# Half-token z tiles, and the attention gate's projection moved into the attention units, in a hybrid decoder step

## The chip, the core and the metric

The kernel runs on one core of one Trainium2 chip. The metric is the device time of one execution in microseconds (us). The engines are named as in the profile: PE is TensorE's matmuls and PEld its weight loads, DVE is VectorE, ACT is ScalarE, POOL is GpSimd, SP is the engine that issues most of the loads. They run side by side, each works through its own list in order, and they meet through semaphores: an instruction may wait until a semaphore has reached a count, and raises another one when it is done.

## The reference, cut to what matters

One layer of a decoder for 512 prompt tokens and 64 sample tokens, D = 1024. One projection of the normed input gives everything; the parts of it that the change touches are z (2048 columns) and `gate_attn` (1024 columns).

```python
h = rms_norm(x, lw['norm_mix_w'])
z, xbc, dt_raw, q, k, v, gate_ssm, gate_attn = split_in_proj(h @ lw['w_in'])
y_ssm, ... = mamba_branch(z, xbc, dt_raw, ...)   # y * silu(z), normed in groups, @ w_ssm_out
o = swa_prompt(q, k, v, sinks) / swa_sample(...) # sliding window attention with sinks
y_attn = o @ lw['w_attn_out']
merged = sigmoid(gate_ssm) * y_ssm + sigmoid(gate_attn) * y_attn
x = x + merged @ lw['w_out']
x = x + peer_ffn(rms_norm(x, lw['norm_ffn_w']), ...)
```

## The kernel before, in words

All 576 tokens (T) lie along the free axis; a weight tile is 128 output columns by 1024 inputs. `project` multiplies one tile: 8 slices of the inputs (k), three products of split operands (high by high, high by low, low by high), and two halves of 288 tokens (HT), so 48 matmuls of 128x288 into two PSUM banks. Before that, ACT copies the raw tile to its high part (`high`, line 1249) as soon as the tile two before it is projected, and POOL subtracts to get the low part (`low`, line 591); two raw and two split slots alternate. `tile_done` counts projected tiles, `split_ready` split ones, and `slot_used` says that a PSUM slot (two banks, two slots) was read.

The program is written out by hand, and the order on each engine is the order of the code. The stages that matter, in order of time:

- **The z stage.** The scan over the sample tokens goes in 8 groups. In each, PE does a small unit (`unit_sample`) and two z tiles (`project_z`); between slices of a z tile it puts small matmuls of the scan, `past_part` (line 812) in one tile and `new_part` (line 826) in the other. ACT's `z_tile` waits for the whole tile, copies the next weights, and applies Silu to both halves into `TMP` (line 1360); the next z tile waits for both Silus, since all z tiles go to the same two banks, PS[2] and PS[3].
- **The q, k, v projections**, 12 tiles.
- **The attention units.** 16 units of prompt (4 chunks by 4 key heads) and 4 of sample, UA = 20. Unit u: PE computes `scores` (line 937), DVE's `front` adds the mask and finds the maxima (1977 to 1957), ACT's `weights` takes four exponentials (1421, 1423), DVE's `back` normalises (1991 to 1994), PE's `turn` transposes the weights (954), ACT's `take` copies them out of PSUM (1433, 1434), PE's `values` multiplies with v (979), and DVE's `take` splits the result to `o_hi`, `o_lo`. The order per engine is staggered: PE does turn(u), scores(u+2), values(u); ACT take(u), weights(u+2); DVE back(u+1), now and then take, front(u+2).
- **The attention output stage.** For each of 8 tiles m PE projects a gate tile and an output tile, then sums the squares of one group of z (`group_sums`, line 1001, with the squares from ACT's `z_square`). ACT applies Sigmoid to the gate in PSUM (1213) and a square root to the sums (`z_std`, 1464); DVE multiplies output by gate (`att`) and norms the group (`yn`, 2039 to 2049).
- Then the SSM output, the output projection and the expert part, which the change leaves alone.

Of the kernel before, what the change touches and what calls it, by code (L numbers as in the profile page):

```python
# [46 lines left out]
UA = UNITS + SB // 2  # L47
PU = CHUNKS * NG
# [15 lines left out]
N_ATT = N_QKV + 12  # L64
N_SSM = N_ATT + 2 * KD
# [25 lines left out]
P_SSM = P_ATT + 2 * KD  # L91
# [103 lines left out]
def build(nc, xT, wt, pu, pv, consts, params, subk, conv_in, ropes, amask, smask, s_in, kct, kc, vc,  # L195
# [3 lines left out]
    act_dram = nc.dram_tensor("activations", [ET, P, DT], F32).ap()  # L199
    v_tiles = pv.rearrange("(i p) c -> i p c", p=P)  # L200

    ctx = ExitStack()
    with ctx:
# [197 lines left out]
        s0_in = [sem(f"s0_in{i}") for i in range(8)]  # L401
        s0_out = [sem(f"s0_out{i}") for i in range(8)]
# [4 lines left out]
        g_in = [sem(f"g_in{i}") for i in range(4)]  # L407
        act_in = [sem(f"act_in{i}") for i in range(4)]
# [41 lines left out]

        zs_ready, yz_ready, zsq_ready, zsq_used, zstd, yn_done = [
            sem(n) for n in ("zs_ready", "yz_ready", "zsq_ready", "zsq_used", "zstd", "yn_done")]
        merged = sem("merged")

# [13 lines left out]
        def _(sp):  # L468
# [28 lines left out]
            def load_states(v):  # L497
                sp.dma_start(S0[v % 8][:, :, :].rearrange("p b c -> p (b c)"), s_in[v, :, :])\
                    .then_inc(s0_in[v % 8], 16)
# [24 lines left out]
            for v in range(2 * NG):  # L524
                if v % 2 == 0:
# [4 lines left out]
                    .then_inc(s0_out[v % 8], 16)  # L530
# [4 lines left out]
                if 1 <= v <= 8:  # L535
                    sp.wait_ge(s0_out[v - 1], 16)
                    load_states(v + 7)
# [3 lines left out]
            with sp.Fori((N_QKV + 5) // 2 + 1, (N_ATT + 3) // 2) as i:  # L541
                for k in range(2):
                    n = Idx(k, i, 2)
                    load(n, dram(wt, n.v))
            load(Idx(N_ATT + 3), dram(wt, N_ATT + 3))
# [11 lines left out]
            load(Idx(N_ATT + 4), dram(wt, N_ATT + 4))  # L557
            with sp.Fori((N_ATT + 5) // 2, N_V // 2) as i:
# [113 lines left out]
        def _(pe):  # L672
# [131 lines left out]
            def past_part(g, i):  # L804
# [5 lines left out]
                if b == 0:  # L810
                    pe.wait_ge(s0_in[v % 8], 16 * (v // 8 + 1))
# [19 lines left out]
            def project_z(m, past=None, new=None):  # L831
# [4 lines left out]
                if m:  # L836
                    pe.wait_ge(zs_ready, m)
                for k in range(KD):
                    for i, (w, x) in enumerate(((whi, HH), (whi, HL), (wlo, HH))):
                        for h in range(2):  # L840
                            mm = pe.matmul(PS[2 + h][:, 0:HT], w[slot][:, k, :], x[:, k, h * HT:(h + 1) * HT],  # L841
                                           start=k == 0 and i == 0, stop=k == KD - 1 and i == 2)
                        if i == 2 and k == KD - 1:
                            mm.then_inc(tile_done, 1)
                    if k % 2:
                        for j in range(2 * k - 2, 2 * k + 2):
                            if past is not None:
                                past_part(past, j)
                            if new is not None:
                                new_part(new, j)  # L850
# [37 lines left out]
            pe.wait_ge(zs_ready, CI)  # L888
# [69 lines left out]
            def values(u):  # L958
                n, g = divmod(u, AKV)
                pe.wait_ge(pt_copied, u + 1)  # L960
                if u >= UNITS:
                    v = u - UNITS
                    pe.wait_ge(o_done, 7 + v)
                    for k in range(2):
                        for g in range(AKV):
                            a, o, q = 64 * (g % 2), 64 * k + 32 * (g // 2), P * k + 32 * g
                            out = PS[6 + v % 2][a:a + 64, o:o + 32]
# [6 lines left out]
                if n and g % 2 == 0:  # L974

                    pe.wait_ge(o_done, n * 2 + g // 2 - 1)
                a = 64 * (g % 2)
                for half in range(2):
                    mm = pe.matmul(PS[6 + g // 2][a:a + 64, :], VK[:, n + half, g * DH:(g + 1) * DH],
                                   PT[:, half, :], start=half == 0, stop=half == 1)  # L980
                mm.then_inc(pv_ready, 1)


# [3 lines left out]
            for u in range(UA):  # L987
                turn(u)
# [16 lines left out]
            def att_pair(i, first=False):  # L1005
                project(Idx(N_ATT, i, 2), Idx(P_ATT, i, 2), HH, HL)
                if first:
                    pe.wait_ge(o_done, UNITS // 2 + SB // 2)
                project(Idx(N_ATT + 1, i, 2), Idx(P_ATT + 1, i, 2), OH, OL)
                group_sums(i, first=first)  # L1010

            att_pair(0, first=True)
            with pe.Fori(1, KD) as i:
                att_pair(i)
# [194 lines left out]
        def _(act):  # L1209
# [172 lines left out]
            for w in range(8):  # L1382
                act.wait_ge(s0_out[w], 32)
# [75 lines left out]
            def z_std(g, first=False):  # L1459
                act.wait_ge(zsq_used, g * 2 + 2)  # L1460
                if not first:
                    act.wait_ge(yn_done, g)
# [7 lines left out]
            p1 = Idx(P_ATT + 1)  # L1470
            for k in range(2):
                z_square(0, k, first=True)
            for k in range(2):
                gate(Idx(N_ATT + 2 * k), Idx(P_ATT + 2 * k), k, 2)
                z_std(k, first=k == 0)
                for j in range(2):
                    z_square(k + 1, j)
            def att_gates(i, last=False):
                for k in range(2):
                    gate(Idx(N_ATT + 2 * k, i, 4), Idx(P_ATT + 2 * k, i, 4), k, 2,  # L1480
                         slot_used[p1.par], i * 2 + (k + p1.half - 1))
                    z_std(i * 2 + k)
                    if not (last and k):
                        for j in range(2):
                            z_square(i * 2 + (k + 1), j)

            with act.Fori(1, KD // 2 - 1) as i:
                att_gates(i)
            att_gates(KD // 2 - 1, last=True)
            act.wait_ge(slot_used[p1.par], p1.half + KD)  # L1490
# [1003 lines left out]
```

## Time and profile before

| what | value |
|---|---|
| median of 3 runs | 2732.56 us (2730.21 to 2738.29) |
| the profiled execution | 2728.41 us, span 2726.5 us |
| mean granted TensorE clock | 0.952 |
| busy shares of the span | PE 92%, PEld 84%, DVE 67%, ACT 39%, POOL 35% |

The span runs from the first to the last instruction; what lies around it is 1.9 us here. The granted clock is a share of the full 2.4 GHz, so 0.50 stands for the lower level, 1.2 GHz.

### The profile page before, as it was taken

Reading aid. Unit: us, or ns where it says so; the run is one execution under the profiler, and the core shown is the slowest. Engines: PE = TensorE matmul, PEld = TensorE weight load, DVE = VectorE, ACT = ScalarE, POOL = GpSimd, SP = SyncE. Lnnn points to the kernel's source line nnn. Section 1 sums busy time; section 2 is a strip of 40 time slices with the busy share of each in tenths; the row PEclk is TensorE's granted clock in tenths of the full one; section 3 lists DMA queues with packets and bytes.
Section 4 is the critical chain, followed back from the end, with each engine's and each line's share of the span. In section 5 each row is a group of like instructions: output and inputs, shape, how many; then the busy total and the mean of one; then the engine's idle time right before and its main releaser. Section 6 shows DMA issues by size and latency. Waiting matters only on the chain.

```text
span 2726.5 us, 44874 instructions
## 1 busy us (share of the span) xinstructions
PE 2513.6 (92%) x14952; PEld 2298.8 (84%) x14952; DVE 1835.6 (67%) x3407; ACT 1069.4 (39%) x2038; POOL 949.8 (35%) x542
## 2 busy tenths in 40 slices
PE   6999779999779999989999899989998999999997
PEld 5998568889438999979989788888898999999996
DVE  5755853333664742148899988879556888888887
ACT  3454752226343522123333478778232222222222
POOL 1333443223001333323455565656332222222221
PEclk8999998899788999989999999999999999999998
DMA  3222243322101222213334477887989999999994
GB/s 130 77 77 86 81 140 110 112 94 100 45 1 38 70 78 85 104 61 115 131 131 145 163 271 277 291 313 278 328 310 312 313 310 310 307 311 311 309 310 160
DMA packets 264993, 490.32 MB, mean 180 GB/s; under 512 B 137248, under 2 KB 172832, under 8 KB 263712
## 3 DMA queue, kind: packets, MB, share of 16 engines
q1 hardware_dynamic: 70256, 225.34, 23.8%
q10 hardware_dynamic: 157776, 129.51, 14.6%
q0 software_dynamic: 36864, 134.23, 14.1%
q8 instruction: 53, 0.87, 0.1%
q14 instruction: 44, 0.36, 0.0%
HBM read 417.59 MB, written 73.39 MB: 180 GB/s over the span
## 4 chain that ended last, share of the span: by engine, by line
PE 45%; issue 34%; POOL 7%; ACT 5%; DVE 4%; DMA 3%; ACTq 1%; DVEq 0%; POOLq 0%; SPq 0%
PE ps L1163 22%; PE ps L1062 7%; POOL wlo L591 7%; PE ps L685 7%; PE ps L841 5%; DMA row<-pu,row_idx 2%; PE ps L826 1%; PE ps L1133 1%; ACT rinv L1578 1%; DMA raw<-wt 1%; DVE seg L1830 1%; ACT g_block L1597 1%; ACT whi L1249 1%; PE ps L812 1%; ACT onehot_i L1582 1%
## 5 line engine op out<-in xcount | busy, mean ns | idle before, releaser
L1249 ACT ACTIVATE whi<-raw 128x1024 fp32r<-128x1024 f32 x373 | 394.9, 1059 | 1421.2 <-PE ps L1163 465.1
L591 POOL TENSOR_TENSOR wlo<-raw,whi 128x1024 fp32r<-128x1024 f32 x215 | 546.5, 2542 | 1056.0 <-ACT whi L1249 1055.7
L1062 PE MATMUL ps<-h_hi,whi 128*128 128x448 f32 x1024 | 382.6, 374 | 16.9 <-POOL wlo L591 11.5
L1062 PE MATMUL ps<-h_lo,whi 128*128 128x448 f32 x1024 | 378.6, 370 | 0.0
L1062 PE MATMUL ps<-h_hi,wlo 128*128 128x448 f32 x1024 | 378.6, 370 | 0.0
L1163 PE MATMUL ps<-act_hi,whi 128*128 128x448 f32 x1000 | 366.1, 366 | 7.3 <-DVE act_lo L1692 7.3
L1163 PE MATMUL ps<-act_lo,whi 128*128 128x448 f32 x1000 | 365.8, 366 | 0.0
L1163 PE MATMUL ps<-act_hi,wlo 128*128 128x448 f32 x1000 | 365.8, 366 | 0.0
L598 POOL DMA_INDIRECT row<-pv,row_idx x128 | 153.6, 1200 | 479.5 <-DVE row_acc L2288 469.0
L2281 DVE TENSOR_TENSOR wlo<-raw,whi 128x1024 fp32r<-128x1024 f32 x158 | 193.7, 1226 | 138.1 <-ACT whi L1249 131.9
L685 PE MATMUL ps<-h_hi,whi 128*128 128x288 f32 x1104 | 246.1, 305 | 28.7 <-DVE h_lo L1692 22.0
L685 PE MATMUL ps<-h_lo,whi 128*128 128x288 f32 x1104 | 240.7, 300 | 0.0
L685 PE MATMUL ps<-h_hi,wlo 128*128 128x288 f32 x1104 | 240.5, 300 | 0.0
L1062 PEld LDWEIGHTS ps<-h_hi,whi 128*128 128x128 f32 x1024 | 195.3, 191 | 36.1 <-POOL wlo L591 12.3
L685 PEld LDWEIGHTS ps<-h_hi,whi 128*128 128x128 f32 x1104 | 181.8, 193 | 36.4 <-issue 15.4
L2257 DVE SCALAR_TENSOR_TENSOR row<-row,h_rows 128x1024 f32<-128x1024 f32 x128 | 181.0, 1443 | 45.2 <-DMA row<-pu,row_idx 45.1
L1062 PEld LDWEIGHTS ps<-h_hi,wlo 128*128 128x128 f32 x1024 | 194.9, 190 | 17.0
L1062 PEld LDWEIGHTS ps<-h_lo,whi 128*128 128x128 f32 x1024 | 195.2, 191 | 16.4
L598 POOL DMA_INDIRECT row<-pu,row_idx x128 | 160.2, 1251 | 138.4 <-DVE row L2257 113.9
L1163 PEld LDWEIGHTS ps<-act_hi,whi 128*128 128x128 f32 x1000 | 188.3, 188 | 22.6 <-issue 7.6
L1163 PEld LDWEIGHTS ps<-act_lo,whi 128*128 128x128 f32 x1000 | 188.4, 188 | 14.9
L1163 PEld LDWEIGHTS ps<-act_hi,wlo 128*128 128x128 f32 x1000 | 188.2, 188 | 14.9
(321 smaller groups left out, 4615.0 us busy)
## 6 DMA issues: line engine op xcount, KB each, us to landing
raw<-wt SPq DMA_DIRECT2D x245, 512.0 KB, 3.2
raw<-pv SPq DMA_DIRECT2D x128, 512.0 KB, 6.0
activations<-tmp ACTq DMA_DIRECT2D x128, 224.0 KB, 2.6
gates_dense<-g_block ACTq DMA_DIRECT2D x7, 4096.0 KB, 14.8
g_tile<-gates_dense ACTq DMA_DIRECT2D x128, 224.0 KB, 5.2
gelu<-activations ACTq DMA_DIRECT2D x128, 224.0 KB, 5.7
a_cum_rows<-decay_sums SPq DMA_DIRECT2D x32, 256.0 KB, 3.2
state_s<-s_in SPq DMA_DIRECT2D x16, 512.0 KB, 4.8
```

The costliest lines, as they stand in the source:

```text
L591: pool.tensor_tensor(lo, raw[n.par][:, :], hi.bitcast(F32), ALU.subtract).then_inc(split_ready, 1)
L598: pool.indirect_dma_start(GR[g % RING][:, :], None, table[:, :], bass.IndirectOffsetOnAxis(ap=IDX[:, s:s + 1], axis=0))\
L685: mm = pe.matmul(PS[2 * p.par + h][:, 0:HT], w[slot][:, k, :], x[:, k0 + k + (l0 if x is xl else 0), h * HT:(h + 1) * HT], start=first and ...
L812: mm = pe.matmul(bank(PU + g)[:, lo:lo + SL], S0[v % 8][:, b, :], UBS[:, NG + g, SL * b:SL * (b + 1)], start=True, stop=True)
L826: mm = pe.matmul(PS[(7, 1)[half]][:, b * P:(b + 1) * P], BMS[g % 2][0:NS, 4 * half + b, :], XDD[0:NS, (2 * g + w) * P:(2 * g + w + 1) * P] ...
L841: mm = pe.matmul(PS[2 + h][:, 0:HT], w[slot][:, k, :], x[:, k, h * HT:(h + 1) * HT], start=k == 0 and i == 0, stop=k == KD - 1 and i == 2)
L1062: mm = pe.matmul(PS[2 * p.par][:, 0:DT], w[slot][:, k, :], x[:, k, 0:DT], start=k == 0 and w is whi and x is HH, stop=k == KD - 1 and w is ...
L1133: mm = pe.matmul(out, OJ[k][:, q, :], AI[k][:, q, :], start=True, stop=True)
L1163: mm = pe.matmul(PS[d][:, 0:DT], w[s][:, d, :], x[b][:, :], start=first and w is whi and x is ACH, stop=False)
L1249: act.activation(whi[slot][:, :, :].rearrange("p k c -> p (k c)"), raw[slot][:, :], ACT.Copy)\
L2257: dve.scalar_tensor_tensor(row[:, :], row[:, :], 1.0, HS[:, :], ALU.mult, ALU.mult, accum_out=dot).then_inc(row_used, 1)
L2281: dve.tensor_tensor(lo, raw[slot][:, :], hi.bitcast(F32), ALU.subtract).then_inc(split_ready, 1)
```

## The change

It has three parts and a few renamings.

1. **z tiles by halves.** `project_z` does all 24 matmuls of the first half of the tokens, then those of the second; each half raises a semaphore (`z_half`, `tile_done`), ACT's Silu follows each half, and a half waits only for the Silu of the same half of the tile before. ACT copies the next weights after the Silus, no longer ahead of them.
2. **The gate's projection moves into the attention units.** The weights are reordered to 8 gate tiles and then 8 output tiles. From unit 4 (GA_AT) on, PE does half a gate tile (24 matmuls into PS[7]) ahead of turn(u); ACT copies it to SBUF and stores it to DRAM (`store_gate`); all attention values go to PS[6] alone.
3. **The attention output stage** projects the 8 output tiles alone, with a `group_sums` between each two; ACT loads the gate tiles back (`gate_back`) and applies Sigmoid in SBUF.

```diff
@@ project_z
-                if m:
-                    pe.wait_ge(zs_ready, m)
-                for k in range(KD):
-                    for i, (w, x) in enumerate(((whi, HH), (whi, HL), (wlo, HH))):
-                        for h in range(2):
+                for h in range(2):
+                    if m:
+                        pe.wait_ge(zs_ready, 2 * m + h - 1)
+                    for k in range(KD):
+                        for i, (w, x) in enumerate(((whi, HH), (whi, HL), (wlo, HH))):
                             mm = pe.matmul(PS[2 + h][:, 0:HT], w[slot][:, k, :], x[:, k, h * HT:(h + 1) * HT],
                                            start=k == 0 and i == 0, stop=k == KD - 1 and i == 2)
...
+            def gate_half(u):
+
+                m, h = divmod(u - GA_AT, 2)
+                n = Idx(N_GA + m)
+                slot = slot_of(n)
+                pe.wait_ge(split_ready, n.v + 1)
+                if u > GA_AT:
+                    pe.wait_ge(ga_used, u - GA_AT)
+                for k in range(KD):
+                    for w, x in ((whi, HH), (whi, HL), (wlo, HH)):
+                        mm = pe.matmul(PS[7][:, 0:HT], w[slot][:, k, :], x[:, k, h * HT:(h + 1) * HT],
+                                       start=k == 0 and w is whi and x is HH, stop=k == KD - 1 and w is wlo)
+                mm.then_inc((ga_half, tile_done)[h], 1)
...
             for u in range(UA):
+                if u >= GA_AT:
+                    gate_half(u)
                 turn(u)
                 if u < UA - 2:
                     scores(u + 2)
...
+            group_sums(0, first=True)
+            pe.wait_ge(o_done, UNITS // 2 + SB // 2)
+            for k in range(2):
+                project(Idx(N_ATT + k), Idx(P_ATT + k), OH, OL)
+                group_sums(k + 1)
...
             def z_tile(m):
-                high(Idx(N_Z + m + 2))
                 if m >= 2:
                     act.wait_ge(yz_ready, m - 1)
                 for h in range(2):
-                    ins = act.activation(TMP[m % 2][:, h * HT:(h + 1) * HT], PS[2 + h][:, 0:HT], ACT.Silu)
-                ins.then_inc(zs_ready, 1)
+                    act.wait_ge((z_half, tile_done)[h], (m, N_Z + m)[h] + 1)
+                    act.activation(TMP[m % 2][:, h * HT:(h + 1) * HT], PS[2 + h][:, 0:HT], ACT.Silu)\
+                        .then_inc(zs_ready, 1)
+                high(Idx(N_Z + m + 2))
...
+            def store_gate(u):
+
+                m, h = divmod(u - GA_AT, 2)
+                act.wait_ge((ga_half, tile_done)[h], (m, N_GA + m)[h] + 1)
+                if m:
+                    act.wait_ge(ga_out[h], 16 * m)
+                cut = RINV[:, h * HT:(h + 1) * HT]
+                act.activation(cut, PS[7][:, 0:HT], ACT.Copy).then_inc(ga_used, 1)
+                act.wait_ge(ga_used, u - GA_AT + 1)
+                act.dma_start(ga_dram[m, :, h * HT:(h + 1) * HT], cut).then_inc(ga_out[h], 16)
+                if h:
+                    high(Idx(N_GA + m + 2))
+
             for u in range(UA):
                 take(u)
                 if u < UA - 2:
                     weights(u + 2)
+                if u >= GA_AT:
+                    store_gate(u)
...
+            def att_gate(n, p, i, k, last=False):
+                m = i * 2 + k
+                act.wait_ge(ga_back[k], i * 16 + 16)
+                act.activation(TMP[k][:, :], TMP[k][:, :], ACT.Sigmoid).then_inc(sig_ready, 1)
+                high(plus(n, 2))
+                z_std(m, first=isinstance(m, int) and m == 0)
+                if not (last and k):
+                    for j in range(2):
+                        z_square(m + 1, j)
+                act.wait_ge(slot_used[p.par], p.half + 1)
+                if not last:
+                    gate_back(m + 2, k)
```

On ACT, in the z stage, these are the rows of the first z tiles before: `whi` is the copy of the weights, `tmp` the Silu, `seg` the decays of the scan.

```order
L1249 ACTIVATE whi_52<-raw_50 128x1024 [waits raw_in1,tile_done]
L1360 ACT_TABLE_LOAD
L1360 ACTIVATE tmp_73<-ps 128x288 x2
L1336 ACTIVATE seg_107<-a_cum_rows_108,a_cum 64x64 [waits y_ready,abc_in0]
L1336 ACTIVATE seg_107<-a_cum_rows_108,a_cum 64x64 x3
L1340 ACT_TABLE_LOAD
```

And the same place of the change:

```order
L1385 ACT_TABLE_LOAD
L1385 ACTIVATE tmp_73<-ps 128x288 [waits z_half]
L1385 ACTIVATE tmp_73<-ps 128x288 [waits tile_done]
L1274 ACTIVATE whi_52<-raw_50 128x1024 [waits raw_in1,tile_done]
L1361 ACTIVATE seg_107<-a_cum_rows_108,a_cum 64x64 [waits y_ready,abc_in0]
L1361 ACTIVATE seg_107<-a_cum_rows_108,a_cum 64x64 x3
L1365 ACT_TABLE_LOAD
```

The first Silu now waits for half a tile, and the copy of the weights stands behind both Silus.

On PE, in an attention unit of the change, behind the 24 matmuls of a gate half (L960 is turn, L943 scores, L985 values, L1000 the next gate half):

```order
L960 MATMUL ps<-consts_sb,scores_155 128x128 [waits pt_copied,p_ready]
L960 MATMUL ps<-consts_sb,scores_155 128x128 x7
L943 MATMUL ps<-k_pad,q 128x256 [waits sc_used]
L943 MATMUL ps<-k_pad,q 128x256 x3
L985 MATMUL ps<-p_turned,v_tok 64x512 [waits o_done,pt_copied]
L985 MATMUL ps<-p_turned,v_tok 64x512
L1000 MATMUL ps<-h_hi,whi_51 128x288 [waits ga_used,split_ready]
```

Before, the row behind values is the next turn; now the next turn, scores and values stand behind the gate half, which waits for `ga_used`, ACT's copy of the half before it.

On ACT, in the same units of the change (L1459 and L1460 are take, L1447 and L1449 weights, L1471 the copy that raises `ga_used`, L1473 the store to DRAM):

```order
L1459 ACTIVATE p_turned<-ps 128x512 [waits pv_ready,pt_ready]
L1460 ACTIVATE p_turned<-ps 128x512
L1447 ACTIVATE scores_155,att_small_157<-scores_155,att_small_157 128x256 [waits m_ready]
L1447 ACTIVATE scores_155,att_small_157<-scores_155,att_small_157 128x256 x3
L1449 ACTIVATE att_small_157<-att_small_157 128x4
L1471 ACTIVATE rinv<-ps 128x288 [waits ga_out0,ga_half]
L1473 DMA gate_att_raw<-rinv 128x288 [waits ga_used]
```

The copy of the gate half stands behind the exponentials of unit u+2, which wait for DVE's maxima (`m_ready`); before, take and weights of the next unit followed each other.

On ACT, in the attention output stage before, for one tile (L1213 is the Sigmoid, L1464 the root, L1457 the squares for the next group):

```order
L1249 ACTIVATE whi_52<-raw_50 128x1024 [waits raw_in1,tile_done]
L1213 ACT_TABLE_LOAD
L1213 ACTIVATE tmp_74<-ps 128x288 x2
L1249 ACTIVATE whi_51<-raw_49 128x1024 [waits raw_in0,tile_done]
L1464 ACT_TABLE_LOAD [waits yn_done]
L1464 ACTIVATE rinv<-ps,params_sb 128x288 [waits zsq_used]
L1464 ACTIVATE rinv<-ps,params_sb 128x288
L1457 ACTIVATE sqz_165<-u_x 128x576 [waits zsq_used]
L1457 ACTIVATE sqz_166<-u_x 128x576 [waits zsq_used]
```

And of the change, for one tile:

```order
L1521 ACT_TABLE_LOAD
L1521 ACTIVATE tmp_74<-tmp_74 128x576 [waits ga_back1]
L1274 ACTIVATE whi_51<-raw_49 128x1024 [waits raw_in0,tile_done]
L1505 ACT_TABLE_LOAD [waits y_scaled]
L1505 ACTIVATE rinv<-ps,params_sb 128x288 [waits zsq_used]
L1505 ACTIVATE rinv<-ps,params_sb 128x288
L1498 ACTIVATE sqz_165<-u_x 128x576 [waits zsq_used]
L1498 ACTIVATE sqz_166<-u_x 128x576 [waits zsq_used]
L1516 DMA tmp_74<-gate_att_raw 128x576 [waits slot_used0]
```

In both the root and the squares of the next group stand behind a copy of weights that waits for a projected tile (`tile_done`); before, PE had two more tiles to project ahead of the next sums, and now it has none.

## Rows read from the trace of the kernel before

**Rows 1.** Stretches: length, busy PE, PEld, DVE, ACT, POOL (x), granted clock, DMA, GB/s.

```profile
385.60:601.40 215.80, 196.50 (x1371) 183.07 (x1370) 75.58 (x105) 56.70 (x100) 67.91 (x33) 0.91 0.30 107
699.00:817.10 118.10, 95.52 (x368) 49.58 (x369) 76.27 (x161) 48.64 (x171) 0.00 (x0) 0.80 0.01 1
817.10:843.00 25.90, 24.43 (x212) 19.54 (x212) 8.72 (x29) 5.88 (x20) 0.00 (x0) 0.70 0.01 1
843.00:961.20 118.20, 118.20 (x832) 114.84 (x831) 75.21 (x65) 56.86 (x76) 37.58 (x16) 0.99 0.20 67
```

**Rows 2.** Waits in the z stage: us in total, times, longest.

```profile
PE ps L841 <- ACT tmp L1360: 18.6, 12, 2.2
```

**Rows 3.** Timeline of the z stage: start, length, instruction, idle before and releaser.

```profile
446.42 0.54 PE L841 MATMUL ps<-h_hi,whi 128*128 128x288 f32 x2
...
452.18 0.63 PE L751 MATMUL ps<-consts_sb,u_x 128*64 128x128 f32 x4
...
453.11 0.53 PE L841 MATMUL ps<-h_hi,whi 128*128 128x288 f32 x2
...
463.12 0.33 PE L778 MATMUL ps<-u_bc_sample 128*64 128x64 f32 x2
465.66 0.58 PE L841 MATMUL ps<-h_hi,whi 128*128 128x288 f32 x2 [2.21 <-ACT tmp L1360]
...
464.81 0.71 ACT L1360 ACTIVATE tmp<-ps 128x288 f32<-128x288 f32 x2
```

**Rows 4.** Timeline of one attention unit of the prompt, PE, DVE and ACT.

```profile
748.14 1.93 PE L979 MATMUL ps<-p_turned,v_tok 128*64 128x512 f32 x4
...
749.78 1.28 DVE L1977 TENSOR_TENSOR scores<-ps,mask_prompt 128x512 f32<-128x512 f32 x2
...
750.00 1.09 PE L954 MATMUL ps<-consts_sb,scores 128*128 128x128 f32 x8
...
751.02 1.99 PE L937 MATMUL ps<-k_pad,q 64*128 64x256 f32 x8
...
752.88 0.51 ACT L1421 ACTIVATE scores<-scores,att_small 128x256 f32<-128x256 f32 x1 [5.04 <-DVE att_small L1957]
...
755.08 0.16 DVE L1991 TENSOR_TENSOR att_small<-att_small 128x4 f32<-128x4 f32 x1 [2.24 <-ACT att_small L1423]
...
756.06 3.61 PE L979 MATMUL ps<-p_turned,v_tok 128*64 128x512 f32 x4 [3.05 <-ACT p_turned L1434]
```

**Rows 5.** PE around that wait: length, busy (x), granted clock, DMA share, GB/s.

```profile
753.00:756.00 3.00, 0.01 (x1) 1.00 0.01 3
756.00:759.40 3.40, 3.34 (x4) 0.51 0.00 0
759.40:762.00 2.60, 2.60 (x15) 0.99 0.00 0
```

**Rows 6.** Timeline, front and exponentials of a sample unit.

```profile
809.91 0.61 DVE L1966 TENSOR_TENSOR scores<-ps,mask_sample 128x192 f32<-128x192 f32 x2
...
811.68 0.45 ACT L1416 ACTIVATE scores<-scores,att_small 128x192 f32<-128x192 f32 x1 [3.71 <-DVE att_small L1957]
...
812.57 0.19 ACT L1418 ACTIVATE att_small<-att_small 128x2 f32<-128x2 f32 x1
```

**Rows 7.** Timeline of the attention output stage: two group sums, and ACT behind the second.

```profile
900.37 2.10 PE L1001 MATMUL ps<-sqz,ones 128*128 128x288 f32 x8
...
915.09 2.10 PE L1001 MATMUL ps<-sqz,ones 128*128 128x288 f32 x8
...
916.47 1.28 ACT L1464 ACT_TABLE_LOAD   x1
...
917.76 0.89 ACT L1464 ACTIVATE rinv<-ps,params_sb 128x288 f32<-128x288 f32 x2
918.54 1.26 ACT L1457 ACTIVATE sqz<-u_x 128x576 f32 x2
```

**Rows 8.** Groups in 845 to 965 us: busy us, mean ns, idle before.

```profile
L1249 ACT ACTIVATE whi<-raw 128x1024 fp32r<-128x1024 f32 x16 | 17.0, 1060 | 66.2 <-PE ps L685 66.2
```

More of the change, by code:

```diff
@@ L400, in build @@
         x_again = [sem(f"x_again{i}") for i in range(2)]
-        s0_in = [sem(f"s0_in{i}") for i in range(8)]
-        s0_out = [sem(f"s0_out{i}") for i in range(8)]
+        s0_moved = [sem(f"s0_moved{i}") for i in range(8)]
         abc_in = [sem(f"abc_in{i}") for i in range(4)]
@@ L406, in build @@
         cache_in = [sem(f"cache_in{i}") for i in range(SB // 2)]
-        g_in = [sem(f"g_in{i}") for i in range(4)]
-        act_in = [sem(f"act_in{i}") for i in range(4)]
+        gated_in = [sem(f"gated_in{i}") for i in range(4)]
         v_in = [sem(f"v_in{i}") for i in range(4)]
@@ L453, in build @@
         merged = sem("merged")
+        y_scaled = sem("y_scaled")
+        ga_half, ga_used, sig_ready = [sem(n) for n in ("ga_half", "ga_used", "sig_ready")]
+        ga_out = [sem(f"ga_out{i}") for i in range(2)]
+        ga_back = [sem(f"ga_back{i}") for i in range(2)]
         score_ready, score_copied, head_done = [
@@ L556, in _ @@
                 sp.dma_start(vw_s[b, WIN - SL:WIN, :], VK[rows, NC, :]).then_inc(stored, 16)
-            load(Idx(N_ATT + 4), dram(wt, N_ATT + 4))
-            with sp.Fori((N_ATT + 5) // 2, N_V // 2) as i:
+            load(Idx(N_GA + 4), dram(wt, N_GA + 4))
+            with sp.Fori((N_GA + 5) // 2, N_V // 2) as i:
                 for k in range(2):
@@ L835, in project_z @@
                 pe.wait_ge(split_ready, n.v + 1)
-                if m:
-                    pe.wait_ge(zs_ready, m)
-                for k in range(KD):
-                    for i, (w, x) in enumerate(((whi, HH), (whi, HL), (wlo, HH))):
-                        for h in range(2):
+                for h in range(2):
[3 more added lines that the diff above has]
+                        for i, (w, x) in enumerate(((whi, HH), (whi, HL), (wlo, HH))):
                             mm = pe.matmul(PS[2 + h][:, 0:HT], w[slot][:, k, :], x[:, k, h * HT:(h + 1) * HT],
                                            start=k == 0 and i == 0, stop=k == KD - 1 and i == 2)
[L843 to L850, printed above, removed]
+                        if k == KD - 1:
+                            mm.then_inc((z_half, tile_done)[h], 1)
+                        if k % 4 == 3:
+                            for j in range(8 * h + k - 3, 8 * h + k + 1):
+                                if past is not None:
+                                    past_part(past, j)
+                                if new is not None:
+                                    new_part(new, j)
             def unit_sample(g):
@@ L1003, in group_sums @@
                     mm.then_inc(zsq_used, 1)
[L1005 to L1014, printed above, removed]
+            group_sums(0, first=True)
[3 more added lines that the diff above has]
+                group_sums(k + 1)
+            with pe.Fori(1, KD // 2 - 1) as i:
+                for k in range(2):
+                    project(Idx(N_ATT + k, i, 2), Idx(P_ATT + k, i, 2), OH, OL)
+                    group_sums(i * 2 + (k + 1))
+            for k in range(2):
+                project(Idx(N_ATT + KD - 2 + k), Idx(P_ATT + KD - 2 + k), OH, OL)
+                if k == 0:
+                    group_sums(KD - 1)
             with pe.Fori(0, KD // 2) as i:
@@ L1469, in _, with gate_back @@
             act.wait_ge(yz_ready, CI)
-            p1 = Idx(P_ATT + 1)
+            act.wait_ge(pv_ready, UA)
+            for h in range(2):
+                act.wait_ge(ga_out[h], 16 * KD)
+            def gate_back(m, k):
+                act.dma_start(TMP[k][:, :], dram(ga_dram, m)).then_inc(ga_back[k], 16)
+            def att_gate(n, p, i, k, last=False):
[10 more added lines that the diff above has]
+                    gate_back(m + 2, k)
+            for k in range(2):
+                gate_back(k, k)
             for k in range(2):
@@ L1473, in _ @@
             for k in range(2):
[L1474 to L1478, printed above, removed]
-                for k in range(2):
[L1480 to L1490, printed above, removed]
+                att_gate(Idx(N_ATT + k), Idx(P_ATT + k), 0, k)
+            with act.Fori(1, KD // 2 - 1) as i:
+                for k in range(2):
+                    att_gate(Idx(N_ATT + k, i, 2), Idx(P_ATT + k, i, 2), i, k)
+            for k in range(2):
+                att_gate(Idx(N_ATT + KD - 2 + k), Idx(P_ATT + KD - 2 + k), KD // 2 - 1, k, last=True)
             for k in range(2):
@@ L2066, in _ @@
                 with dve.Fori(first, last) as i:
-                    own.enter(i, first, 14)
+                    own.enter(i, first, 12)
                     att_pair(i, half)
@@ L2399 @@
     t = [tile(win, o_dt)] + tiles(win, o_x, CX) + tiles(win, o_z, CI) + tiles(wq, 0, KD) + tiles(win, o_k, 2) + tiles(win, o_v, 2)
-    for m in range(KD):
-        t += [tile(win, o_ga + m * P), tile(wa, m * P)]
+    t += tiles(win, o_ga, KD) + tiles(wa, 0, KD)
     for m in range(KD):
```

65 lines of the change are left out of this document (36 added, 29 removed).

## The prediction

> **What bounds the kernel now.** I read the stages first, by stretch, then in each stage what PE waits for, then the timeline of one round of it. PE is busy nearly all the time, so a stage is worth what PE loses in it: to waits, or to the lower clock that follows them.
>
> The z stage takes 215.8 us at a mean granted clock of 0.91 [rows 1]. PE waits there for ACT's Silu, 12 times and 18.6 us in all [rows 2]; the timeline shows why: the Silus of both halves come after the whole tile and the copy of weights, and PE, which needs both banks again, stands for 2.21 us [rows 3].
>
> The prompt units of the attention take 118.1 us for 16, 7.4 us each, at a clock of 0.80 [rows 1]. Here the bound is not PE but a chain between two engines: DVE's front from 749.78 to 752.88, 3.1 us, ACT's exponentials to 755.08, 2.2 us, DVE's back, and round again; ACT idled 5.04 us for DVE's maxima and DVE then 2.24 us for ACT [rows 4]. PE fits its 4.9 us a unit beside that (turn 1.0, scores 2.0, values 1.9 [rows 4]) and waits in between.
>
> The attention output stage takes 118.2 us with PE busy throughout at a clock of 0.99 [rows 1]: PE-bound.
>
> **z by halves.** At full clock, half of a tile with new parts runs from 446.42 to 452.18, so the tile is 11.5 us; the small unit takes 0.93 us, to 453.11; the tile with past parts 10.0 us, to 463.12, and 0.33 us of scores [rows 3]. That is 22.8 us a group, 8 groups make 182 us against 215.8: 33 us less. 18.6 us of them are the waits, the rest the clock behind them. The number of matmuls and of weight loads stays the same. The wait goes because the Silu of half 0 runs under half 1, some 5 us, and costs ACT 0.36 us (half of 0.71) and perhaps a table load; nothing on DVE or POOL is late by it, since they are busy 35 and 31% of the stage [rows 1]. The copy of weights that moves behind the Silus is due a whole tile later. Bounds: 0 if another wait takes its place, 36 us; I take 33.
>
> **Half a gate tile in each unit from 4 on.** A tile costs (900.37 to 915.09, less 2.1 for the sums) / 2 = 6.3 us [rows 7], a half 3.2 us. What matters is the new wait. Gate half u+1 waits for ACT's copy of half u; that copy stands behind the exponentials of unit u+2; those wait for DVE's front of unit u+2; that waits for scores(u+2); and scores(u+2) stand on PE behind gate half u and turn(u). So the units, which had overlapped, become one loop: half 3.2, turn 1.0, scores to their end 2.0, front 3.1, exponentials 2.2 [rows 4], copy 0.4 [rows 3], and an estimated 0.2 for handing over (the rows follow each other within 0.05): 12.1 us. Queued behind the waiting half on PE are turn, scores and values, so take and the next maxima are late too; DVE's back and ACT's take have room in the loop.
>
> PE works 8.1 us of that round and stands 4.0. After a wait of 3.05 us [rows 4] the granted clock was 0.51 over the next 3.4 us [rows 5], half speed, which cost 1.7 us of work. So I take 13.8 us a round; bounds are 12.1 (clock stays) and 17.3 (all PE work at half speed, as values 3.61 us against 1.93 [rows 4]). Ten rounds, 4 to 13: 10 x (13.8 - 7.4) = 64 us. Rounds 14 and 15 wait for a sample unit's front, 1.8 us, and exponentials, 1.1 us [rows 6]: about 10.9 us, so 7 us for both. The four sample units have PE on their path; each takes 3.2 us more, 13 us. Sum: 84 us more, bounds 62 and 135. The copies and stores on ACT (0.4 us, an issue, and every second unit 1.06 us for weights [rows 8]) lie in ACT's waits; weights arrive in time, since a tile lasts two units.
>
> The Trainium skill (Perfetto Trace Analysis, Optimizing Tensor Performance, Matmuls) advises that independent groups of matmuls rotate through different PSUM banks, so that emptying one overlaps the next. All gate halves here share one bank, against that advice. Read alone, it would charge only the copy of each half, 16 x 0.6 = 10 us on top of the PE work; no run shows that yet, and by the order of ACT's list the wait is for all that stands ahead of the copy, hence 84.
>
> **The attention output stage.** Eight gate projections leave it, 8 x 6.3 = 50 us of PE work. But the sums for tile m+1 now stand right behind projection m, and need squares that ACT makes after the copy of weights that waits for projection m. So behind each projection PE waits: copy 1.06 us [rows 8], table load 1.28, root 0.89, squares 1.26 [rows 7], with handing over 4.7 us; then sums 2.1 and projection 6.3: 13.1 us. A wait of 4.7 us costs clock as above: 14.8 us. Seven such rounds are 104 us; the head (load the gates back, two squares, sums, first projection) some 12 us. 116 against 118: 2 us less. DVE's 75.21 us of work [rows 1] is 9.4 us a tile, below that. Bounds: 101 us (clock stays), 169 us (always half speed). The last norm ends some 13 us behind projection 7, and two projections of the next stage, 12.8 us, cover it. Sigmoid and the loads back run under the next projection; without that cover they would add 2 us of Sigmoid and table load and one transfer per tile.
>
> **Sum.** The profiled execution took 2728.4 us (span 2726.5). 2728.4 - 33 + 84 - 2 = 2777, 49 us more. The median of the runs, 2732.6, is 4 us above that execution, so I forecast a median of 2780 us, 1.8% slower. Alone, this case has 2762 to 2802. Under 0.3%, 8 us, this kernel's timing cannot tell a change from none.
>
> **Rivals**, all as medians.
>
> - *The clock holds in both loops.* 12.1 and 13.1 us a round: +62 for the units, -17 for the output stage, -33: 2744. For it: the clock falls late, it was still 1.00 while PE stood from 753 to 756. Against: 0.51 behind that wait [rows 5]. Chance 0.10.
> - *The interleaving works; faster.* If the copy of a gate half is served before the next half is due, so that PE alone sets the round, units take 8.1 us instead of 7.4 (12 x 0.7 = 8), sample units 13 more, the output stage is DVE's 9.4 us a tile (-40), z -33: 2681. It decides at one point: the copy would have to end before DVE's next front begins. For it: PE idles in the units and is the bound in the output stage [rows 1]. Against: the order of ACT's list. Chance 0.09. The Trainium skill (Perfetto Trace Analysis, Optimization Strategy) says that interleaving regimes with different bounds may help; this rival is what that would give.
> - *z gains little*, 9 us or so, since ACT or DVE waits anew: 2804. Against: both are under 36% busy there. Chance 0.10.
> - *The lower clock all through both loops*: +135, +50, -33: 2885. For it: clock 0.70 in the sample units [rows 1]. Chance 0.05.
>
> **Chances.** My forecast has 0.66. The range 2742 to 2816 takes in the first and the third rival and leaves out some 0.16. Faster by over 0.3% comes from the interleaving and a little from the first: 0.10; within 0.3%: 0.05; slower: 0.85.
>
> **What would show it.** Right: no wait of PE for Silu in the z stage, its clock near 1.0, its length near 182 us; rounds of 13 to 14.5 us in the units, with PE's first gate matmul waiting about 4 us for ACT's copy each time; in the output stage a wait of 4 to 5 us for squares ahead of each sum. Wrong: rounds of 8 to 9 us, or group sums that start right behind a projection, or DVE as the last to be waited for.

## The result and the profile after

The changed kernel takes 2774.61 us (median of 4 runs, 2771.18 to 2775.28) against 2731.39 us for the kernel before, run beside it (4 runs, 2728.76 to 2738.29): ratio 1.0144, 95% interval 1.0121 to 1.0167, so 43 us slower. The forecast was 2780. The profiled execution spans 2773.5 us, 47.0 more than before, at a mean clock of 0.953.

I measure stages from the start of one matmul to the start of another, the same ones in both kernels: z from its first to its last matmul, the units from the first transposition to the last values, the output stage from there to its last projection matmul. "To units" holds the q, k, v projections; "rest" is all behind the output stage, "ahead" all before z.

| us | ahead | z | to units | units | output stage | rest | span |
|---|---|---|---|---|---|---|---|
| before | 385.6 | 213.8 | 99.6 | 142.9 | 117.2 | 1767.4 | 2726.5 |
| after | 384.8 | 178.1 | 100.8 | 220.1 | 120.2 | 1769.5 | 2773.5 |
| difference | -0.8 | -35.7 | +1.2 | +77.2 | +3.0 | +2.1 | +47.0 |
| forecast | 0 | -33 | 0 | +84 | -2 | 0 | +49 |

The stretches of the three stages after the change, with the columns of [rows 1]; z reaches here to the first matmul behind it, as there, and the ends of the others differ a little from the table's:

```profile
384.80:564.20 179.40, 179.40 (x1371) 168.38 (x1370) 77.28 (x106) 55.93 (x99) 67.81 (x32) 0.99 0.36 129
663.70:883.80 220.10, 172.95 (x960) 132.32 (x960) 85.51 (x187) 68.16 (x213) 18.29 (x8) 0.85 0.08 29
888.00:1004.50 116.50, 84.67 (x449) 74.73 (x448) 59.28 (x63) 44.85 (x58) 16.39 (x7) 0.84 0.15 48
```

In z, PE is now busy all the time, at a clock of 0.99 (0.91 before). In the output stage the opposite came about: PE was busy for all of its 118.2 us before, and now stands for 31.8 of 116.5, and its clock falls from 0.99 to 0.84. Two waits of PE head the list of waits (us in total, times, longest), and both are new; the wait for Silu of [rows 2] is gone. A third new one is small: values, which all go to one bank now, wait for DVE's `take`.

```profile
PE ps L1000 <- ACT rinv L1471: 40.8, 12, 3.9
PE ps L1023 <- ACT sqz L1498: 34.3, 8, 4.6
PE ps L985 <- DVE o_lo L2065: 4.2, 2, 3.8
```

The z stage after, timeline of ACT: the Silu (L1385) now runs once per half tile, behind the half that it reads.

```profile
439.74 0.41 ACT L1385 ACTIVATE tmp<-ps 128x288 f32<-128x288 f32 x1 [5.29 <-PE ps L847]
...
451.00 0.41 ACT L1385 ACTIVATE tmp<-ps 128x288 f32<-128x288 f32 x1 [3.24 <-PE ps L847]
451.31 1.05 ACT L1274 ACTIVATE whi<-raw 128x1024 fp32r<-128x1024 f32 x1
...
462.45 0.41 ACT L1385 ACTIVATE tmp<-ps 128x288 f32<-128x288 f32 x1 [5.29 <-PE ps L847]
```

From 439.74 to 462.45 is one group of two tiles and a small unit: 22.7 us. ACT waits for PE, not PE for ACT.

One attention unit after, timeline of PE, DVE and ACT (L1000 gate half, L960 turn, L943 scores, L985 values, L2028 DVE's front, L1447 exponentials, L1471 the copy of the gate half):

```profile
733.17 0.58 PE L1000 MATMUL ps<-h_hi,whi 128*128 128x288 f32 x1 [3.89 <-ACT rinv L1471]
...
738.69 1.04 PE L960 MATMUL ps<-consts_sb,scores 128*128 128x128 f32 x8
739.66 1.99 PE L943 MATMUL ps<-k_pad,q 64*128 64x256 f32 x8
741.58 1.93 PE L985 MATMUL ps<-p_turned,v_tok 128*64 128x512 f32 x4
...
741.69 1.29 DVE L2028 TENSOR_TENSOR scores<-ps,mask_prompt 128x512 f32<-128x512 f32 x2 [7.29 <-PE ps L943]
...
744.79 0.51 ACT L1447 ACTIVATE scores<-scores,att_small 128x256 f32<-128x256 f32 x1 [3.94 <-DVE att_small L2008]
...
746.87 0.39 ACT L1471 ACTIVATE rinv<-ps 128x288 f32<-128x288 f32 x1
...
747.40 0.37 PE L1000 MATMUL ps<-h_hi,whi 128*128 128x288 f32 x1 [3.89 <-ACT rinv L1471]
```

This is the loop that the prediction described, each link released by the one before it: half and turn, scores, front from 741.69 to 744.79, exponentials to 746.87, copy, next half. PE's gate matmuls had been done at 738.69; their copy began 8.2 us later. The clock in the same round (length, busy PE, ..., clock behind POOL's column):

```profile
729.30:733.10 3.80, 0.00 (x0) 0.00 (x0) 1.46 (x6) 2.46 (x10) 0.00 (x0) 0.77 0.00 0
733.10:738.10 5.00, 4.93 (x20) 4.96 (x21) 1.26 (x2) 0.00 (x0) 0.00 (x0) 0.50 0.09 30
738.30:743.50 5.20, 5.20 (x25) 3.07 (x23) 1.71 (x3) 1.08 (x2) 0.00 (x0) 1.00 0.00 0
```

Most of the half runs at 0.50 behind the wait, the rest of PE's work at 1.00. The ten rounds of units 4 to 13 last from 694.03 to 829.12, 13.5 us each in the mean. The first, whose half waits for no copy, takes 12.15 us (to 706.17). The nine behind a wait take 13.7 in the mean: seven 13.5 us, and two, of which the one shown is the first, 14.2 us.

One tile of the attention output stage after, timeline of PE and ACT (L1023 group sums, L691 projection, L1505 root, L1498 squares):

```profile
932.71 3.89 PE L1023 MATMUL ps<-sqz,ones 128*128 128x288 f32 x8 [4.59 <-ACT sqz L1498]
936.22 0.65 PE L691 MATMUL ps<-o_hi,whi 128*128 128x288 f32 x2
...
942.55 0.43 PE L691 MATMUL ps<-o_hi,wlo 128*128 128x288 f32 x2
947.57 4.21 PE L1023 MATMUL ps<-sqz,ones 128*128 128x288 f32 x8 [4.59 <-ACT sqz L1498]
...
943.11 1.06 ACT L1274 ACTIVATE whi<-raw 128x1024 fp32r<-128x1024 f32 x1 [8.46 <-PE ps L691]
944.18 1.28 ACT L1505 ACT_TABLE_LOAD   x1
945.48 0.89 ACT L1505 ACTIVATE rinv<-ps,params_sb 128x288 f32<-128x288 f32 x2
946.26 1.25 ACT L1498 ACTIVATE sqz<-u_x 128x576 f32 x2
```

ACT, idle for 8.46 us, starts the copy of weights when the projection ends, and root and squares follow it, with PE standing for 4.59 us. The sums, 2.10 us at full clock [rows 7], take 3.9 and 4.2 behind that wait.

### The profile page after: what moved, and what is told of

Its sections match the earlier page's. It is cut to its first block, busy times and chain, and to the rows that moved or that the text cites. A ratio compares the mean times of both kernels' runs of the same rounds, so it can differ in the third digit from the quotient of the medians.

```text
span 2773.5 us, 44800 instructions
## 1 busy us (share of the span) xinstructions
PE 2513.8 (91%) x14952; PEld 2306.0 (83%) x14952; DVE 1823.9 (66%) x3407; ACT 1076.8 (39%) x2046; POOL 952.0 (34%) x542
## 4 chain that ended last, share of the span: by engine, by line
PE 36%; DVE 8%; ACT 4%; DMA 3%; issue 3%; ACTq 1%; POOL 1%; DVEq 0%; SPq 0%
PE ps L1188 22%; PE ps L1087 11%; PE ps L691 2%; DMA raw<-wt 2%; DMA row<-pu,row_idx 1%; PE ps L1158 1%; ACT rinv L1629 1%; DVE onehot_pick L2263 1%; ACT g_block L1648 1%; ACT whi L1274 1%; DVE onehot_pick L2260 1%; DVE expert_parts L2266 1%; POOL wlo L597 1%; ACT onehot_i L1633 1%; DVE pick L2240 0%
## 5 line engine op out<-in xcount | busy, mean ns | idle before, releaser
L2336 DVE TENSOR_TENSOR wlo<-raw,whi 128x1024 fp32r<-128x1024 f32 x158 | 193.6, 1225 | 135.5 <-ACT whi L1274 129.1
L691 PE MATMUL ps<-h_hi,whi 128*128 128x288 f32 x976 | 216.1, 304 | 28.5 <-DVE h_lo L1743 21.8
L1087 PEld LDWEIGHTS ps<-h_hi,whi 128*128 128x128 f32 x1024 | 194.9, 190 | 35.1 <-POOL wlo L597 11.3
L691 PE MATMUL ps<-h_lo,whi 128*128 128x288 f32 x976 | 213.1, 301 | 0.0
L691 PE MATMUL ps<-h_hi,wlo 128*128 128x288 f32 x976 | 212.9, 300 | 0.0
L691 PEld LDWEIGHTS ps<-h_hi,whi 128*128 128x128 f32 x976 | 160.2, 193 | 35.1 <-issue 15.4
```

Source lines behind the costliest of these rows:

```text
L691: mm = pe.matmul(PS[2 * p.par + h][:, 0:HT], w[slot][:, k, :], x[:, k0 + k + (l0 if x is xl else 0), h * HT:(h + 1) * HT], start=first and ...
L1087: mm = pe.matmul(PS[2 * p.par][:, 0:DT], w[slot][:, k, :], x[:, k, 0:DT], start=k == 0 and w is whi and x is HH, stop=k == KD - 1 and w is ...
L2336: dve.tensor_tensor(lo, raw[slot][:, :], hi.bitcast(F32), ALU.subtract).then_inc(split_ready, 1)
```

## The experiments

The theory: the new waits come from where two things stand in ACT's list, and nothing else about the change costs more than PE's work for it. Rivals: the shared PSUM bank, the clock by itself, or the gate work as such. Medians of whole runs carry a few us that do not belong to the edits: the stages behind the output stage, equal in all kernels, took 1765 to 1779 us in the profiled executions. So the stage lengths decide, and the medians are given beside them.

**Each part alone.** First z by halves in the kernel before (with two arrays of semaphores merged into one, as the change does, for want of free ones); then the change with its z part undone. The line that the first adds and the second takes away:

```diff
+                for h in range(2):
+                    if m:
+                        pe.wait_ge(zs_ready, 2 * m + h - 1)
```

> The kernel before with the z tiles by halves alone; the attention stays as before. My theory: the z stage falls from 215.8 to about 183 us and nothing else moves, so 33 us under the kernel before, about 2698 us. Rival, that the z part and the gate part need each other, or that the z stage's gain is given back at the next wait: 2715 us or more.

> The change with its z part undone: z tiles whole, gate halves in the attention units. My theory: the two parts add up, so the z stage is back at 216 us and the rest as in the changed kernel, 80 us over the kernel before, about 2808 us. Rival, that the parts interact (a later start shifts loads or the clock): off from that by 10 us or more.

Measured: z alone 2694.6 us, ratio 0.986 (0.9828 to 0.9892), z stage 177.9 us, units 144.8, output stage 117.6. The gate's move alone 2802.73 us, ratio 1.0246 (1.0204 to 1.0289), z stage 211.6, units 220.0, output stage 120.2. The parts hardly touch each other: the z part gives back 35.9 us in the kernel before (213.8 to 177.9) and 33.5 in the change (211.6 to 178.1), units and output stage are as long as in the change, and the loss lies in the gate's move alone.

**What of z is the halves.** The kernel before with whole tiles, where only ACT's order is changed:

```diff
             def z_tile(m):
-                high(Idx(N_Z + m + 2))
                 if m >= 2:
                     act.wait_ge(yz_ready, m - 1)
+                act.wait_ge(tile_done, N_Z + m + 1)
                 ...
                 ins.then_inc(zs_ready, 1)
+                high(Idx(N_Z + m + 2))
```

> The kernel before, whole z tiles, but ACT applies the Silus ahead of the copy of the next weights. PE's wait should shrink from 2.2 to some 1.2 us. If the clock then holds, most of the 33 us come by this alone, about 2710 us; if the shorter wait still brings the clock down, only some 8 to 10 us, about 2722 us. The change needs the halves only in the second case.

Measured: 2712.79 us, ratio 0.9917 (0.9885 to 0.995); z stage 193.2 us. The wait for Silu and the z stretch of this kernel:

```profile
PE ps L841 <- ACT tmp L1360: 7.1, 6, 1.2
```

```profile
383.30:576.50 193.20, 186.11 (x1363) 174.28 (x1362) 68.53 (x105) 52.89 (x96) 66.21 (x32) 0.95 0.35 120
```

So 20.6 of the 35.7 us come from taking the copy of weights out of Silu's way, and the halves on top of that give the other 15: 7.1 us of waiting, and about 8 of clock, which was 0.95 with waits of 1.2 us and 0.99 with none. The result lies between the two cases of the expectation, since the clock fell to 0.50 behind three of the six waits (those that end at 429.31, 456.24 and 552.99) and held behind the others. Halves without the copy's new place were not tried, so the parting holds in this order only.

**The copy of the gate half ahead of the exponentials.** One call moved in ACT's loop; PE's order, the bank and all work stay:

```diff
             for u in range(UA):
+                if u >= GA_AT:
+                    store_gate(u)
                 take(u)
                 if u < UA - 2:
                     weights(u + 2)
-                if u >= GA_AT:
-                    store_gate(u)
```

> The changed kernel, but ACT copies a gate half ahead of the unit's take and exponentials instead of behind them; PE's work and order are the same. My theory (the loop over the copy's place in ACT's list): the wait of 3.9 us ahead of each half is gone, rounds of the prompt units fall from 13.6 to some 8.3 us, about 2727 us in all. Rival, that PE's added load, or one shared bank, sets the rounds: the bank is still shared and the load the same, so within 10 us of 2775 us.

Measured: 2733.37 us, ratio 1.0005 (0.9979 to 1.0031); units 172.2 us instead of 220.1. The stretch of the rounds with gate halves, and one round of PE and ACT:

```profile
692.00:790.00 98.00, 93.02 (x573) 69.75 (x572) 58.87 (x121) 48.49 (x146) 12.63 (x6) 1.00 0.14 46
```

```profile
728.99 1.03 PE L960 MATMUL ps<-consts_sb,scores 128*128 128x128 f32 x8
729.96 1.99 PE L943 MATMUL ps<-k_pad,q 64*128 64x256 f32 x8
732.12 1.90 PE L985 MATMUL ps<-p_turned,v_tok 128*64 128x512 f32 x4 [0.17 <-DVE o_lo L2065]
733.95 0.40 PE L1000 MATMUL ps<-h_hi,whi 128*128 128x288 f32 x1
...
737.26 0.93 PE L960 MATMUL ps<-consts_sb,scores 128*128 128x128 f32 x7
...
729.19 0.41 ACT L1471 ACTIVATE rinv<-ps 128x288 f32<-128x288 f32 x1 [0.21 <-PE ps L1000]
...
735.09 0.51 ACT L1447 ACTIVATE scores<-scores,att_small 128x256 f32<-128x256 f32 x1 [3.93 <-DVE att_small L2008]
```

ACT now stands ready for 0.21 us until the half is done, and the copy, at 729.19 to 729.60, is over before PE starts its scores; the next half starts at 733.95 without a wait. Rounds are 8.27 us (728.99 to 737.26) instead of 13.5, and PE is busy for 93.0 of 98 us, at a clock of 1.00. With PE's list as it is, the place of the copy is what closes the loop, and the one bank by itself costs no wait: it is still the only one.

**The same loop cut on PE's side**, the half behind the values of its unit:

```diff
-                if u >= GA_AT:
-                    gate_half(u)
                 turn(u)
                 ...
                 values(u)
+                if u >= GA_AT:
+                    gate_half(u)
```

> The changed kernel, but PE does the gate half behind values(u) instead of ahead of turn(u); ACT's list is the changed kernel's. My theory: scores(u+2) no longer stand behind the half that waits, so the loop is cut here too, rounds of some 8.3 us, about 2730 us. Rival, that the copy behind the exponentials is by itself too late for one shared bank: rounds stay over 12 us, 2765 us or more.

Measured: 2738.4 us, ratio 1.0018 (0.9985 to 1.005); rounds of 8.0 and 8.5 us in turn, units 174.7. Scores no longer stand behind the half that waits, so the loop is open, and the copy is in time though ACT's list is unchanged: in one round the half ends at 732.33 and the copy, behind the exponentials, starts at 732.37. The output stage is 5.7 us longer than after (125.9), since the last half now stands behind the last values.

**The clock in the loop.** 28 useless matmuls, whose results nobody reads, behind the values of units 4 to 13; the loop itself is unchanged:

```diff
                 values(u)
+                if GA_AT <= u < UNITS - 2:
+                    for _ in range(28):
+                        pe.matmul(PS[4][:, 0:HT], HH[:, 0, 0:P], HH[:, 0, 0:HT], start=True, stop=True)
```

> The changed kernel with 28 useless matmuls of 128x288 (3.7 us at full clock) behind values(u) of units 4 to 13, into a bank that is free then: they fill PE's wait for the copy, and the loop stays as it is. My theory (of a round of 13.6 us some 1.5 is lost to the lower clock behind the wait): the clock stays high, rounds fall to some 12.2 us, 12 to 15 us less in all, about 2761 us. Rival, that the clock plays no part and the loop alone takes 13.6 us: 2775 us, or more with the added work.

Measured: 2765.49 us, ratio 1.0105 (1.0067 to 1.0143); units 203.1 us, 17.0 less than after with 280 more matmuls. The stretch of these rounds in the changed kernel and with the filling, and PE's rows of a round (L1016 is the filling):

```profile
693.00:830.00 137.00, 97.96 (x450) 75.91 (x449) 54.41 (x108) 42.17 (x134) 9.47 (x4) 0.86 0.08 26
692.00:830.00 138.00, 134.52 (x860) 107.66 (x859) 60.43 (x128) 47.95 (x150) 11.94 (x5) 1.00 0.10 32
```

```profile
708.36 1.03 PE L960 MATMUL ps<-consts_sb,scores 128*128 128x128 f32 x8
...
713.11 3.96 PE L1016 MATMUL ps<-h_hi 128*128 128x288 f32 x28
...
720.31 1.03 PE L960 MATMUL ps<-consts_sb,scores 128*128 128x128 f32 x8
```

A round is 11.95 us: the forecast's 12.1 for a loop at full clock. PE's own work is as long now, so one might take the filling for the bound; but the loop is still closed: the copy ends at 716.92 and the next half starts at 717.07, 0.15 us later, as in the changed kernel (747.25 and 747.40). The first round of the changed kernel, 12.15 us without a wait ahead of its half, says the same. The clock therefore takes 1.5 us of a round of 13.5 and 1.7 of the mean of 13.7, and the loop the other 3.7 above e3's 8.27.

**The squares ahead of the copy of weights**, in the output stage:

```diff
                 act.activation(TMP[k][:, :], TMP[k][:, :], ACT.Sigmoid).then_inc(sig_ready, 1)
-                high(plus(n, 2))
                 z_std(m, first=isinstance(m, int) and m == 0)
                 if not (last and k):
                     for j in range(2):
                         z_square(m + 1, j)
+                high(plus(n, 2))
```

> The changed kernel, but in the attention output stage ACT takes the root and the next squares ahead of the copy of weights that waits for the projected tile. My theory: PE's waits of 4.6 us ahead of the group sums shrink, a tile takes 10 to 11 us instead of 14.6 and then DVE's norm sets it, about 2748 us. Rival, that DVE's norm already sets that stage: no gain, 2775 us.

Measured: 2734.12 us, ratio 1.0014 (0.9989 to 1.004); output stage 77.8 us instead of 120.2. Its stretch, and a round of PE, DVE and ACT:

```profile
876.20:954.00 77.80, 70.60 (x451) 65.00 (x451) 58.33 (x65) 49.08 (x63) 17.36 (x8) 0.96 0.26 85
```

```profile
908.48 2.21 PE L1023 MATMUL ps<-sqz,ones 128*128 128x288 f32 x8 [0.21 <-ACT sqz L1498]
...
918.26 2.21 PE L1023 MATMUL ps<-sqz,ones 128*128 128x288 f32 x8 [1.19 <-ACT sqz L1498]
...
908.51 0.82 DVE L1735 TENSOR_TENSOR att<-ps,tmp 128x288 f32 x2 [0.88 <-PE ps L691]
909.25 3.74 DVE L2090 RECIPROCAL rinv<-rinv 128x576 f32<-128x576 f32 x1
913.25 1.55 DVE L2094 SCALAR_TENSOR_TENSOR u_x<-u_x,params_sb,rinv 128x576 f32 x2 [0.26 <-DVE rinv L2090]
...
918.06 3.74 DVE L2090 RECIPROCAL rinv<-rinv 128x576 f32<-128x576 f32 x1
...
914.88 1.28 ACT L1505 ACT_TABLE_LOAD   x1 [3.00 <-DVE u_x L2094]
916.17 0.89 ACT L1505 ACTIVATE rinv<-ps,params_sb 128x288 f32<-128x288 f32 x2
916.95 1.25 ACT L1498 ACTIVATE sqz<-u_x 128x576 f32 x2
```

The gain, 42 us, was some 15 larger than expected: not only the copy's 1.06 us left the wait. With it in front, root and squares could not start before the projection's end; now they run under the projection as soon as DVE has scaled the group before. For that the change also has a wait that is no renaming: ACT's root waits for the scaling (`y_scaled`) and no longer for the end of the norm (`yn_done`), whose last row ends at 917.41, after the root has started at 916.17; what this is worth was not tried by itself. The rounds are 8.8 and 9.8 us in turn, and PE waits 0.2 and 1.2 us in them. What is left is a chain over DVE and ACT: reciprocal and scaling, then ACT's root into the same `rinv`, then the reciprocal again, behind `att`, which in every second round waits 0.88 us for the projection.

**Both together** (e7, and e10 for a second time), and beside e10 a variant, e9, with both and the gate halves in units 0 to 15 instead of 4 to 19, so in none of sample:

```diff
-GA_AT = UA - 2 * KD
+GA_AT = 0
-                if u >= GA_AT:
+                if GA_AT <= u < GA_AT + 2 * KD:
```

> The changed kernel with both reorderings on ACT (gate copy ahead of take, root and squares ahead of the weights' copy). If both loops are as I say, the gains nearly add: about 2700 us, 30 us under the kernel before, and near the z part alone; then moving the gate is worth nothing by itself, since what the output stage saves is paid in the units. If the output stage becomes bound by PE alone: 2680 us.

> Both reorderings of ACT's list as in e7_both, and the gate halves in units 0 to 15 instead of 4 to 19, so that each lies in a unit of the prompt and none in a unit of sample. Theory (a half is hidden where PE has slack, and only there; in the prompt units of before PE worked 4.9 of 7.4 us, in the sample units 24.4 of 25.9): 16 prompt rounds of 8.3 us as in e3_copy_first are 133 us, the sample units go back to 26, so the units take some 159 us instead of 173, the rest stays, 2668 us. Rival (what the halves cost is the same wherever they stand, 30 us more than before in all): units 173 us, 2681 us, as e7_both.

> The kernel of e7_both once more, beside e9_early on the same chip, so that a difference of 13 us between them can be told. Both theories: 2681 us, units 173 us, attention output stage 78 us.

Measured: e7 2681.55 us, ratio 0.9804 (0.9779 to 0.983), units 173.3 us, output stage 78.5. Again 2689.95, ratio 0.9842 (0.9802 to 0.9882), 174.2 and 77.2. The early halves 2674.28, ratio 0.979 (0.9753 to 0.9828), units 159.7, output stage 78.6. The 2700 us expected of e7 were missed, since the output stage gained 42 us here too and not the 27 expected of e4; and with that, units and output stage together are 10.6 us shorter than with z alone (251.8 against 262.4), so that moving the gate is worth something. Its other case, 2680 us, came in number, but PE is not alone the bound there: it still waits 7.2 us for the squares.

The stretches of the prompt units, up to the first transposition of a sample unit, and of the sample units, up to the last values: of e9, then of e10; and the sample units before:

```profile
662.80:791.90 129.10, 124.04 (x729) 90.92 (x729) 78.27 (x158) 63.66 (x192) 18.79 (x8) 1.00 0.15 49
791.90:822.50 30.60, 27.23 (x208) 21.50 (x208) 8.72 (x29) 5.53 (x23) 0.00 (x0) 0.59 0.06 18
```

```profile
664.30:794.20 129.90, 121.22 (x656) 84.31 (x656) 77.98 (x158) 59.92 (x186) 14.11 (x6) 0.94 0.11 35
794.20:838.50 44.30, 39.36 (x305) 35.17 (x304) 10.33 (x29) 9.22 (x29) 4.68 (x2) 0.80 0.14 43
```

```profile
817.10:841.90 24.80, 23.33 (x208) 18.50 (x208) 8.14 (x27) 5.88 (x20) 0.00 (x0) 0.71 0.01 1
```

Beside e10, on the same chip, the units are 14.5 us shorter, and nearly all of it lies in the sample units (30.6 against 44.3): the prompt units take as long with 16 halves as with 12. The two parts of the sum did not come as expected, and 159 us is in part luck. The prompt units take 129.1 us and not 133, since the first half runs ahead of the first transposition, where PE otherwise waits 5.8 us for DVE; between there and the last unit of prompt the rounds take 8.1 to 8.3 us. The sample units did not go back to their 24.8 us, at a clock of 0.59 against 0.71. The medians differ by 15.7; their intervals against the kernel before overlap, so that the stage lengths, not the medians, carry this. Both e7 and e9 are faster than the kernel before and the change.

## Why the prediction was right

**The sum.** +49 us were forecast for the profiled execution and +47.0 came, closer than the terms were: the units came 7 us under their forecast, the output stage 5 over, z 3 under, and 2 to 3 us were added elsewhere. That these cancel is luck; each term's cause is not.

**z.** Forecast 22.8 us a group and -33; measured 22.7 and -35.7. The wait went, no other took its place, and the clock rose to 0.99, as argued. The prediction put the cause on the whole tile and the copy of weights together; e8 parts them, 20.6 us for the copy's place and its clock, 15 for the halves.

**The units.** The step "the units become one loop" held: e3 takes one link out and the round falls from 13.5 to 8.27 us. Its length without the clock's loss was forecast as 12.1 and measured as 11.95 in e6; the clock's loss as 1.7 and measured as 1.5 in most rounds, 1.7 in the mean of the nine behind a wait. Ten rounds took 135.1 us where 138 were forecast, mainly because the first has no wait; rounds 14 and 15 took 18.6 (829.12 to 847.67) where 21.8 were; the sample units 36.1 (847.67 to 883.8) where 39 were (25.9 and 13). These three make -9, the first four units and the ends of the stage 2 more, and +84 became +77.

**The output stage.** The step "behind each projection PE waits 4.7 us" held: 4.59. Mis-sized was the clock behind it: 1.7 us were taken, and the seven rounds (886.45 to 994.02) are 15.4 us each against 13.1 without a loss, so 2.3 each, and +3 came where -2 was forecast. e4 shows that the wait hung on the place of the copy of weights.

**The rule on PSUM banks** that the prediction weighed (the Trainium skill, Perfetto Trace Analysis, Optimizing Tensor Performance, Matmuls) asks for rotation. In e3 the one bank costs no wait, since 5 us of other matmuls lie between two halves; the estimate by it, 10 us, is seen neither in the change (77) nor in e3.

**The rivals.** "The clock holds" fell to the 0.50 in the rows above. Two of its terms don't come out of the prediction's own numbers: rounds 14 and 15 at full clock are 9.7 us by the links named there, which makes the units +65 and not +62, and seven rounds of 13.1 with the head of 12 make 104 and not 101; so it stands for 2750 us and not 2744, which decides nothing here. "The interleaving works", 2681 us with the copy served in time, is not what the change does, but e7 is just that kernel: 2681.55, with rounds of 8.3 us where 8.1 were worked out and output tiles of 9.6 (837.86 to 905.27 for seven) where 9.4 were. The match to a microsecond is luck: +21 for the units and -40 for the output stage came as +30 and -39, z gave 3 more, and the same kernel took 2689.95 on another chip. Its condition (the copy ends before the next front) is enough, as e3 shows, but not the only way: in e5 the front starts at 727.11, ahead of the copy at 732.37, and the loop is open too. "z gains little" fell to the z stretch, and "low clock throughout" to the 1.00 of the rows behind the gate half.

What stays open: whether a second bank would free the loop without moving the copy was not tried, since scores, transposes, values and gate halves use all eight. Why the sample units of e9 run at 0.59, and the same units before at 0.71, was not tested. The wait of values for their one bank, 4.2 us in all, was not tried by itself.

## What to carry to other kernels

Work put into idle time of one engine also takes a place in the in-order list of the engine that empties it: follow the list of the reader to the instruction that frees the buffer, and ask whether anything ahead of it waits, by way of others, for the work that the buffer holds back. If so, two overlapped chains become one loop, and the price of a round is the sum of all its links (12.0 us here, and 1.5 more for the clock) where the same work, with the loop open, takes 8.3. Moving one call, copy ahead of exponentials or squares ahead of a weight copy, gave back 48 and 42 us, together twice what the change had cost.

## What was not expected of the hardware

- Work that nobody needs made the loop faster: 280 matmuls in PE's waits shortened the units by 17.0 us, with the clock of the stretch at 1.00 and without them at 0.86.
- Short waits cost clock too, though not each time: behind three of six waits of 1.2 us the z stage of e8 fell to 0.50. In all it was granted 0.95 and took some 8 us more beyond the waits themselves.
- The price of a wait differed where nothing else did: of the nine rounds behind a wait of 3.6 to 3.9 us, seven took 13.5 us and two 14.2, with a gate half of 4.9 us in the seven and of 5.7 us in the two.
